# Turning the next expert block's rows in quarters, and waiting later for the last activation chunk

**Trace summary.** The page is one execution under the profiler, slowest core; times in us unless marked ns, Lnnn a source line. Parts: engine busy times, 40 slices in busy tenths (PEclk is TensorE's granted clock), DMA queues, the critical chain, the costliest instruction groups (busy, mean ns, idle before and its releaser), DMA issues. The chain is left out here.

```text
span 2979.0 us, 44546 instructions
## 1 busy us (share of the span) xinstructions
PE 2512.8 (84%) x17937; PEld 1869.3 (63%) x17937; DVE 1852.7 (62%) x2155; ACT 957.1 (32%) x1338; POOL 178.0 (6%) x268
## 2 busy tenths in 40 slices
PE   6966889579898899996989868988499999999992
PEld 5755657158764788885767747747265656566561
DVE  5366687963532544336566664422589899898873
ACT  2102122001120100002221221202388888787860
POOL 1131000220100000000000000000200000000001
PEclk9978889757999999998899989998699999999995
DMA  4554322433624222123222212241699999999963
GB/s 172 134 172 178 120 96 107 108 106 131 203 109 169 84 87 105 59 86 114 89 109 94 89 61 90 109 152 75 231 358 387 383 379 391 378 393 377 392 251 93
DMA packets 156880, 537.70 MB, mean 180 GB/s; under 512 B 15787, under 2 KB 51543, under 8 KB 149057
## 3 DMA queue, kind: packets, MB, share of 16 engines
q1 hardware_dynamic: 122018, 439.46, 39.2%
q0 software_dynamic: 18528, 85.75, 8.5%
q10 hardware_dynamic: 16128, 9.64, 1.2%
HBM read 501.55 MB, written 45.80 MB: 184 GB/s over the span
## 5 line engine op out<-in xcount | busy, mean ns | idle before, releaser
L765 PE MATMUL vector_unit<-arena,weight_parts 128*128 128x260 bf16 (+1 forms) x3888 | 450.5, 277 | 26.5 <-DVEq L2646 11.9
L765 PEld LDWEIGHTS vector_unit<-arena,weight_parts 128*128 128x128 f16 (+1 forms) x3888 | 383.9, 99 | 87.5 <-DVEq L2646 12.6
L1357 PE MATMUL vector_unit<-weight_parts,arena 128*128 128x512 bf16 (+3 forms) x1536 | 318.7, 364 | 3.7 <-PE scalar_unit L1319 3.0
L765 PE MATMUL scalar_unit<-arena,weight_parts 128*128 128x260 bf16 (+3 forms) x2160 | 249.1, 277 | 14.3 <-DVE arena L1921 14.1
L1357 PEld LDWEIGHTS vector_unit<-weight_parts,arena 128*128 128x128 f16 (+1 forms) x1536 | 148.4, 98 | 150.4 <-issue 7.8
L765 PEld LDWEIGHTS scalar_unit<-arena,weight_parts 128*128 128x128 f16 (+2 forms) x2160 | 212.8, 99 | 47.2 <-issue 9.4
L2758 DVE SCALAR_TENSOR_TENSOR weight_parts<-stream_ring,weight_parts 128x2048 f16<-128x2048 f32 (+2 forms) x108 | 204.8, 1942 | 21.6 <-ACT weight_parts L1765 21.3
L2758 DVE SCALAR_TENSOR_TENSOR weight_parts<-arena,weight_parts 128x2048 f16<-128x2048 f32 (+2 forms) x106 | 196.5, 1898 | 26.8 <-ACT weight_parts L1765 26.8
L1173 PE MATMUL scalar_unit<-arena,weight_parts 128*128 128x260 bf16 (+1 forms) x1536 | 178.9, 278 | 9.7 <-ACT arena L1673 7.7
L1855 DVE TENSOR_TENSOR weight_parts<-stream_ring,weight_parts 128x4096 bf16<-128x4096 f32 (+3 forms) x45 | 184.2, 4094 | 1.5
L1402 ACT ACTIVATE squares<-residual 128x520 f32<-128x520 f32 x56 | 35.6, 637 | 455.2 <-DVEq L1932 210.7
(11 more groups left out here) (484 smaller groups left out, 3627.3 us busy)
## 6 DMA issues: line engine op xcount, KB each, us to landing
stream_ring<-in_expert_w_gu SPq DMA_DIRECT2D x80, 1024.0 KB, 9.0
arena<-in_expert_w_gu SPq DMA_DIRECT2D x80, 1024.0 KB, 9.0
arena<-in_expert_w_dn SPq DMA_DIRECT2D x64, 704.0 KB, 7.6
stream_ring<-in_expert_w_dn SPq DMA_DIRECT2D x64, 704.0 KB, 7.5
stream_ring<-in_mem_kv SPq DMA_DIRECT2D x16, 2048.0 KB, 7.6
stream_ring<-in_ffn_w_gu SPq DMA_DIRECT2D x11, 2048.0 KB, 7.8
stream_ring<-in_xattn_wkv SPq DMA_DIRECT2D x8, 2048.0 KB, 7.9
stream_ring<-in_w_in_odd SPq DMA_DIRECT2D x8, 2048.0 KB, 7.9
```

The lines of the kernel that those rows point to most:

```text
L765: ins = mm(u[0:cols, a * 512:a * 512 + w], weight if i else weight.bitcast(F16), x.bitcast(F16) if j else x, start=(k == 0 and i + j == 0) ...
L1357: ins = mm(bank, stay if x else stay.bitcast(F16), move.bitcast(F16) if w else move, start=(k == 0 and x + w == 0), stop=(k == kc - 1 and ...
```

**Starting point.**

- time, median of 3 (lowest to highest): 2983.22 us (2970.61 to 2984.97)
- the profiled execution: span: 2979.0 us
- PE, PE weight load (share of the span): 84%, 63%
- DVE, ACT (share of the span): 62%, 32%
- DMA: 537.70 MB, mean 180 GB/s

**Computes.**

```python
def moe_ffn(h, w_r, b_r, w_gu, w_dn):
    hf = h.reshape(-1, shp[-1])
    logits = (hf @ w_r).astype(f32) + b_r.astype(f32)
    top_v, top_i = lax.top_k(logits, TOP_K)
    wts = jax.nn.softmax(top_v, axis=-1)
    comb = jnp.sum(jax.nn.one_hot(top_i, N_EXPERTS, dtype=f32) * wts[..., None], axis=1)
    y = jnp.zeros(hf.shape, f32)
    for ex in range(N_EXPERTS):
        g, u = jnp.split(hf @ w_gu[ex], 2, axis=-1)
        y = y + comb[:, ex:ex + 1] * ((jax.nn.silu(g) * u) @ w_dn[ex]).astype(f32)
```

**Modification.** The next block's rows are turned one quarter (one fill) behind each of chunks 1, 2, 3 and 4, in place of two fills behind each of chunks 3 and 4. The first `dn` unit waits at its start for hidden chunk 4 only, and for chunk 5 ahead of its eleventh and last step. PE's own wait for its finished row turns goes, with the `rows_turned` semaphore: the fetch of later rows waits on the count of `turned` instead.

```diff
     def rows_after(i):
         kind, b, c = eunits[i]
-        return (b + 1, c - 3) if kind == "gu" and c in (3, 4) and b + 1 < BLOCKS else None
+        return (b + 1, c - 1) if kind == "gu" and c in (1, 2, 3, 4) and b + 1 < BLOCKS else None
+
+    rows_full, hidden_full, _fill = {}, {}, 4
+    rows_full[0] = 4
+    for _i in range(len(eunits)):
+        for _at in turned_after(_i):
+            _fill += 1
+            hidden_full[_at] = _fill
+        if rows_after(_i):
+            _fill += 1
+            rows_full[rows_after(_i)[0]] = _fill
...
             if b >= 3:
-                pool.wait_ge(sem("rows_turned"), b - 2)
+                pool.wait_ge(sem("turned"), rows_full[b - 3])
...
-        def turn_rows(b, part):
-            if part == 0:
+        def turn_rows(b, quarter):
+            if quarter == 0:
                 pe.wait_ge(sem(f"rows_in{b % 3}"), 16 * (b // 3 + 1))
-            row = XR[:, b % 3, :].bitcast(BF16)
-            for half in range(2):
-                bank = next_fill()
-                for k in range(4):
-                    lo = part * D + (4 * half + k) * P
-                    data = row[:, lo:lo + P]
-                    ins = mm(bank[:, k * P:(k + 1) * P], data if part else data.bitcast(F16), ident_b[:, :] if part else ident_h[:, :],
-                             start=True, stop=True)
-                ins.then_inc(sem("turned"), 1)
-            xt_full[b] = fills[0]
-            if part:
-                pe.wait_ge(sem("turned"), fills[0])
-                pe.sem_inc(sem("rows_turned"), 1)
+            row, part = XR[:, b % 3, :].bitcast(BF16), quarter // 2
+            bank = next_fill()
+            for k in range(4):
+                data = row[:, (4 * quarter + k) * P:(4 * quarter + k + 1) * P]
+                ins = mm(bank[:, k * P:(k + 1) * P], data if part else data.bitcast(F16), ident_b[:, :] if part else ident_h[:, :],
+                         start=True, stop=True)
+            ins.then_inc(sem("turned"), 1)
...
             if c == 0:
-                pe.wait_ge(sem("turn_free"), xt_full[b] if kind == "gu" else ht_full[b])
+                pe.wait_ge(sem("turn_free"), rows_full[b] if kind == "gu" else hidden_full[(b, 4)])
...
             for k in range(kc):
+                if kind == "dn" and c == 0 and k == EXP_C - 1:
+                    pe.wait_ge(sem("turn_free"), hidden_full[(b, 5)])
...
-        def read_rows(b, part):
-            for half in range(2):
-                bank = full_bank()
-                dst = XT[b % 2][:, part, 4 * half:4 * half + 4, :].rearrange("p k m -> p (k m)")
-                A(dst if part else dst.bitcast(F16), bank, ACT.Copy).then_inc(sem("turn_free"), 1)
+        def read_rows(b, quarter):
+            bank, part, half = full_bank(), quarter // 2, quarter % 2
+            dst = XT[b % 2][:, part, 4 * half:4 * half + 4, :].rearrange("p k m -> p (k m)")
+            A(dst if part else dst.bitcast(F16), bank, ACT.Copy).then_inc(sem("turn_free"), 1)
```

More of the change, by code:

```diff
@@ L1296, in _ @@
         pe.wait_ge(sem("scalar_unit_free"), due("scalar_unit_free", 0) + UNITS)
-        fills, xt_full, ht_full = [0], {}, {}
+        fills = [0]
         def gate_bank(g):
@@ L1335, in turn_hidden @@
             ins.then_inc(sem("turned"), 1)
-            ht_full[b] = fills[0]
-        turn_rows(0, 0)
-        turn_rows(0, 1)
+        for quarter in range(4):
+            turn_rows(0, quarter)
         for i, (kind, b, c) in enumerate(eunits):
@@ L1801, in read_hidden @@
             ins.then_inc(sem("turn_free"), 1)
-        read_rows(0, 0)
-        read_rows(0, 1)
+        for quarter in range(4):
+            read_rows(0, quarter)
         for i, (kind, b, c) in enumerate(eunits):
@@ L2758, in low_part @@
                 V.scalar_tensor_tensor(half[:, 1, words_].bitcast(F16), eslot(m % RING)[:, words_], WSCALE, half[:, 0, words_], ALU.mult, ALU.subtract).then_inc(sem("e_low"), 1)
[L2760 to L2766, removed]
         low_part(0)
@@ L2781, in _ @@
                 if g >= 2:
-                    dve.wait_ge(sem("turned"), fill_of[g - 2])
+                    dve.wait_ge(sem("turned"), hidden_full[divmod(g - 2, 6)])
                 high = HIDP[c % 2][:, 0, 0:n * P].bitcast(F16)
```

**Estimate beforehand.** PE was taken to bound the expert stage, with DVE and the DMA close behind. Blocks falling from 47.90 to about 46.1 us would save 1.8 us times 15, 27 us, giving 2956 us, between 2943 and 2976.

**Outcome.** Run time went down by 1.3%.

The changed kernel takes 2941.57 us (median of 4 runs, 2937.89 to 2945.15) against 2980.51 us for the kernel before (4 runs, 2970.61 to 2984.97): 38.9 us less, a ratio of 0.987 with a 95% interval of 0.9849 to 0.9891. The profiled executions have spans of 2943.5 and 2979.0 us.

A forecast was written before the change was run, and what follows sets the result against it.

The forecast's parts named there:

- Fifteen blocks at 2.15 us: Expert stage: removing PE's three kinds of wait, 8.6 us over four blocks, would give 32 us and a block of 45.75 us.
- A block of about 46.1 us: Expert blocks: DVE needs 43.3 us, DMA 44.1 to 46.9 us; new PE waits for weights leave 1.8 us saved per block.
- The way to a slower kernel: Expert units: ACT's copies ahead of weight parts delay weights, PE waits some 1 us more a block: 2998 us; chance 0.04.

**Why the prediction was wrong in size and right in cause.**

The forecast was 2956 us (2943 to 2976) from 27 us saved; 38.9 us were measured, just outside the range. The direction and the mechanism held, two terms of the sum were mis-sized: together they put the block at 46.1 us where 45.49 us were measured, some 9 us over fifteen blocks. The other 5 to 6 us of the miss lie within the spread of the runs: the forecast started from 2983.22 us, where the kernel before came out at 2980.51 us with a fourth run, and about 3 us of the gain are not in the blocks' pitch. From the same start, the 36 us that the pitch gives would have led to 2947 us, inside the range.

- **The cause of the gain is shown.** TensorE (PE) lost four waits in each expert block, of three kinds: two for a free bank at the next rows' turns, one for the last hidden chunk ahead of the down projection, one for its own finished turns. Its products stayed the same, at a granted clock of 1.00 in both kernels. The block's pitch (the time from one block's down projection to the next one's) fell from 47.90 to 45.49 us, 2.41 us. Turning the rows in quarters without the own wait gave, alone, 1.53 us a block (pitch 46.37 us); moving the last hidden chunk's wait, alone, gave 0.88 us (pitch 47.02 us). They sum to the 2.41 us of both. Fifteen blocks at 2.41 us are 36 us. From the start of the first unit to the end of the last down projection the profiled executions shrank from 771.1 to 736.6 us, 34.4 us. That has one block of 46.9 us in it, and a last down projection of 17.13 us for 16.26 us before. In both kernels PE stands still for 3.2 us shortly ahead of that last one, and its granted clock over the next 5 us of products was 0.50 in the changed kernel and 0.66 before; this unit took 15.84 to 17.13 us over six kernels, so the difference isn't put down to the change. The rest of the 38.9 us lies within the spread of the runs (the interval of the ratio is 32 to 45 us).

- **"Fifteen blocks at 2.15 us": too small, because a wait costs more than its idle time.** The sum took the waits' idle time as the trace lists it. But in a stream each group of products starts 0.17 us before the one ahead of it has ended, and after a wait it can't: four turning products took 0.40 us after a wait and 0.22 us in a stream, the down projection 14.58 and 14.41 us, a gate/up unit 5.35 (with a wait added ahead of it) and 5.18 us. Moving the down projection's wait alone removed 0.70 us of idle time and shortened the block by 0.88 us. These 0.17 us, the restart, are shown as busy, so the idle time of the table of waits misses it. With four waits gone from a block: 2.15 + 4 x 0.17 = 2.83 us. The Trainium skill, "TensorE: Matmul & The Clock Gate" ("Single matmul latency"), gives a warm, isolated matmul a constant of (398 / 2.4) ns, 166 ns, beyond its columns; the 0.17 us of this trace agrees.

- **A wait that the forecast left out.** PE now reaches the turn of hidden chunk 4 before VectorE (DVE) has it ready, behind the half-sized unit: 0.27 us idle and 0.18 us of restart in a usual block. It takes 0.45 us back: 2.83 - 0.45 = 2.38 us, against 2.41 us measured.

- **"A block of about 46.1 us", as the rest of the pipeline takes some back: this step failed.** The forecast expected new waits of PE for weights, and none came in a usual block. Nothing was taken back but one late load in 14 blocks (a block of 46.9 us, 1.4 us over). With nearly half of the weight traffic left out the pitch stayed at 45.49 us. With a third of PE's products left out instead, the blocks came every 44.8 us: the limit of the DMA and the vector engines together, below PE's 45.49 us. (With both left out, in one run, they came every 43.1 us with DVE busy for 98.96 of 100 us.) The forecast had put the DMA's limit between 44.1 and 46.9 us and took 46.1 us, with no row behind that choice. Its upper figure scaled 387 GB/s from a busy share of 0.98 to one of 1.00. But the share reads 1.01 to 1.02 when the DMA is full, and the mean rate is then 403 to 409 GB/s; scaled to 1.02, the 387 GB/s would have been 403. The lower figure, from the rate of a full window (420 GB/s), was near the truth.

- **The way to a slower kernel did not come.** It was that ScalarE's (ACT's) copies, put ahead of its weight parts in each unit, would make weights late. ACT was busy for 38.24 us of 45.48, as it was for 38.60 us of 47.90, and PE waits for no weights in the usual block.

**What to carry to other kernels.**

Price a wait by the distance between the starts of the work around it, not by the idle time in the table: here the engine's restart of 0.17 us was counted as busy. Before allowing for a give-back, ask at which rate the next engine runs when it is full, not at its average scaled up; and check which operation the engine will now reach early. When the total is noisy, the pitch of a repeated stage tells tenths of a us a block apart, and shows whether two parts of a change add up.

**What the runs showed of the hardware.**

- A wait of PE for its own finished product, followed by the next product, cost about 0.24 us: 0.05 us idle and about 0.17 us of restart. In the kernel before, such a wait showed 0.29 us idle; there PE also raised a semaphore behind it. Whether that instruction is the difference wasn't tried.
- One core's DMA moved 403 to 409 GB/s as a mean over whole blocks, rows written out among it; the queue of the weights alone moved 17.21 MB in the 45.38 us from 2487.62 us on, 379 GB/s. The Trainium skill, "DMA: Bandwidth & Descriptors" (its section "Specifications"), lists about 358 GB/s as HBM's limit for a core and 435 GB/s as the fabric's. Its section "Measured (HBM→SBUF, 128 partitions, SWDGE, issued from GpSimd)" says that a core gets about the first when both cores of the memory domain stream. Here one core ran, and both rates were above the first and below the second.
- With the DMA full, a single load came late: one of the changed kernel's took 17.55 us from issue to landing where the median of such 1 MB loads was 9.8 us, and PE waited 1.3 us for what hung on it. Without half the traffic no block was long. Why that load in particular was late stays open.
